# The Fourier branch of a hybrid layer on eight cores: symmetry folds moved ahead of the projection and behind the branch product

**Trace summary.** How to read it: one execution, slowest core, us unless ns; L and a number is a source line. 1 busy time by engine, 2 the same in 40 slices (tenths; PEclk the granted TensorE clock), 3 DMA queues, 4 the chain that set the end, 5 groups by cost and what they waited for, 6 DMA issues and landing times.

```text
span 4564.9 us, 65681 instructions; the slowest of 8 cores (4553.3 to 4564.9 us)
## 1 busy us (share of the span) xinstructions
PE 4388.0 (96%) x24684; PEld 2218.6 (49%) x24684; DVE 2160.5 (47%) x4356; ACT 1236.9 (27%) x2065; POOL 383.0 (8%) x377
## 2 busy tenths in 40 slices
PE   2699999999999999999999999999999999999999
PEld 1365575565655554444444444444444444444444
DVE  2724234224224245579755555555555553222544
ACT  2534234233243210037642222232232230000000
POOL 3200000000000001146300000000000000000000
PEclk9999999999999999999999999999999999999999
DMA  9635336235144237878523233233233336437553
GB/s 200 173 59 108 67 61 120 53 75 113 38 92 96 69 91 192 200 202 219 161 62 73 58 64 82 55 64 79 55 64 79 80 59 231 154 132 260 199 187 118
DMA packets 261992, 518.28 MB, mean 114 GB/s; under 512 B 61488, under 2 KB 186832, under 8 KB 238768
## 3 DMA queue, kind: packets, MB, share of 16 engines
q0 software_dynamic: 47424, 215.04, 24.2%
q1 hardware_dynamic: 164432, 261.28, 18.0%
q10 hardware_dynamic: 49824, 37.76, 3.1%
HBM read 565.91 MB, written 145.28 MB: 156 GB/s over the span
## 4 chain that ended last, share of the span: by engine, by line
PE 92%; DMA 3%; DVE 2%; ACT 1%; issue 1%; SPq 0%; DVEq 0%; POOL 0%; ACTq 0%; POOLq 0%
PE ps L2079 33%; PE ps L2275 16%; PE ps L845 12%; PE ps L1708 6%; PE ps L886 5%; PE ps L1835 5%; PE ps L914 3%; PE ps L969 3%; PE ps L824 3%; DMA wbuf<-w_ada 2%; PE ps L927 1%; PE ps L945 1%; PE ps L854 1%; DVE hT L397 1%; DMA pcol<-posemb 0%
## 5 line engine op out<-in xcount | busy, mean ns | idle before, releaser
L2079 PE MATMUL ps<-h2T_over,wu 128*128 128x512 bf16 x7040 | 1522.8, 379 | 0.0
L2079 PEld LDWEIGHTS ps<-h2T_over,wu 128*128 128x128 bf16 x7040 | 689.6, 98 | 832.0 <-issue 3.8
L2275 PE MATMUL ps<-wd,zb 128*128 128x512 bf16 x3432 | 740.9, 379 | 0.0
L2103 ACT ACTIVATE cbuf<-ps,cvT 128x512 f32<-128x512 f32 x440 | 341.8, 778 | 983.5 <-PE ps L2079 983.5
L845 PE MATMUL ps<-hT,wbuf 128*128 128x512 bf16 x2560 | 583.5, 381 | 0.0
L2275 PEld LDWEIGHTS ps<-wd,zb 128*128 128x128 bf16 x3432 | 335.8, 98 | 404.9
L2143 DVE SCALAR_TENSOR_TENSOR cbuf<-ps,cvT,cbuf 128x511 f32<-128x511 f32 x352 | 263.4, 748 | 457.6 <-ACT cbuf L2103 457.2
L845 PEld LDWEIGHTS ps<-hT,wbuf 128*128 128x128 bf16 x2560 | 245.4, 98 | 270.7 <-issue 7.0
L886 PE MATMUL ps<-hT,wbuf 128*128 128x512 bf16 x1280 | 288.9, 384 | 3.7 <-DVE hT L397 3.7
L1835 PE MATMUL ps<-wout,mxt_over 128*128 128x512 bf16 x1280 | 283.2, 380 | 4.0 <-DVE slot_over L1877 3.1
L2146 DVE SCALAR_TENSOR_TENSOR cbuf<-ps,cvT,cbuf 128x511 f32<-128x511 f32 x352 | 263.9, 750 | 38.1 <-DVE cbuf L2143 1.8
(11 more groups left out here) (253 smaller groups left out, 4037.1 us busy)
## 6 DMA issues: line engine op xcount, KB each, us to landing
zb<-z_d SPq DMA_DIRECT2D x80, 704.0 KB, 6.8
wu<-w_up POOLq DMA_DIRECT2D x44, 1024.0 KB, 8.3
wbuf<-w_in POOLq DMA_DIRECT2D x32, 1024.0 KB, 12.3
wad<-w_ada POOLq DMA_DIRECT2D x64, 512.0 KB, 6.0
z_d<-zs SPq DMA_DIRECT2D x44, 640.0 KB, 3.7
wdb_d<-w_down POOLq DMA_DIRECT2D x44, 512.0 KB, 12.1
sg_d<-sgs SPq DMA_DIRECT2D x160, 128.0 KB, 2.4
x_d<-slot_over POOLq DMA_DIRECT2D x20, 1024.0 KB, 8.7
```

Source lines behind the costliest of these rows:

```text
L2079: mm = pe.matmul(PS[b][:, :], lhsT=wus[n % NWU][:, k, (j % 2) * 128:(j % 2 + 1) * 128], rhs=h2T[tb][:, k, :], start=(k == 0), stop=(k == K ...
L2103: act.activation(out=cb[:, part, tb * 512:(tb + 1) * 512], in_=PS[up_bank(s)][:, :], func=AF.Identity, bias=cvT[:, 3, blk:blk + 1], scale= ...
L2275: mm = pe.matmul(PS[bk][:, :], lhsT=zb[u % 2][jp][:, jl, ti * 128:(ti + 1) * 128], rhs=wd[jp][:, jl, qq * 512:(qq + 1) * 512], start=(jg = ...
```

**Old kernel.**

| | us |
|---|---|
| measured time, median of 3 (4584.71 to 4589.77) | 4587.18 |
| span of the profiled execution, slowest core (cores: 4553.3 to 4564.9) | 4564.9 |
| TensorE matmul busy | 4388.0 (96%) |
| VectorE busy | 2160.5 (47%) |
| ScalarE busy | 1236.9 (27%) |
| GpSimd busy | 383.0 (8%) |
| TensorE's share of the chain that ended last | 92% |
| Granted TensorE clock, cores of the chip | 0.994 to 0.995 |

**Task.**

```python
h = _layernorm(x) * (1.0 + sc1) + sh1
p = h @ w_in
q, k, v, o, gates, fr, ga, gb = jnp.split(p, splits, axis=-1)
hm = _mlstm_bidir(...)                       # 4 heads of 256 channels
hm = jax.nn.sigmoid(o) * hm_normed
# Fourier branch: Re(2-D DFT over (positions, group channels)) per channel group
fr = fr.reshape(B, T, 4, 256)
fr = jnp.fft.fft2(fr, axes=(1, 3), norm="ortho").real.reshape(B, T, 1024)
mixed = jax.nn.sigmoid(ga) * (hm @ w_br_m) + jax.nn.sigmoid(gb) * (fr @ w_br_f)
x = _layernorm(ALPHA * x + g1 * (mixed @ w_out), ln1_g, ln1_b)
# then the SwiGLU channel mixer with a width-3 convolution
```

**Change tried.** Four things change.

1. Tokens t and T-t of hT are added (E) or subtracted (O) before the projection, in 24 pieces of up to 4 x 512 columns through a ring of five buffers; VectorE makes 18 of them and GpSimd 6. The projection weights' channel halves are likewise added and subtracted, two groups on each engine. The host reorders the projection and branch weights and splits channel 128 of each group off (`w_nyq`, one more 128-column part).
2. Of the latent tokens, the first and the second half of the folded range are combined again after the projection (`x_combine`) so that even and odd frequencies need separate tables of half the length.
3. The channel DFT works on XE, XN and XO with 129, 129 and 128 columns; the token DFT writes frE and frO for 1283 and 1282 positions and no longer the mirrored ones.
4. The branch weights' halves are added and subtracted on GpSimd. The merge makes the even and odd products ye and yo, VectorE forms direct and mirrored tokens from them, GpSimd multiplies by the second gate, VectorE by the first, and VectorE adds. The mixer output of the scan (hmT) keeps its products.

The order of the side work changes with it; the last head's end steps are now placed 8 ahead of the projection and 3, 3, 3 and 4 behind its parts.

```diff
-        for g in range(4):
-            for j in range(2):
-                for tb in range(5):
-                    yield ("x", g, j, tb), n % 4, (V, S)[n % 2]
-                    n += 1
-                    if side <= NT:
-                        yield ("side", side), None, None
-                        side += 1
-
...
+    XU = [("E", 0), ("O", 0), ("E", 1), ("O", 1), ("E", 2), ("O", 2)]
+    XW = [wbufs[jb(28)], wbufs[jb(29)], wbufs[jb(30)], wx4]
+    WE = [wad_b[:, :, :], XW[0][:, :, 0:128], XW[1][:, :, 0:128], XW[2][:, :, 0:128]]
+    WO = [XW[g][:, :, 128:256] for g in range(4)]
+    ES_FIRST, ES_AFTER = 8, (3, 3, 3, 4, 0, 0)
...
+    def fold_piece(eng, ln, hold, p):
+
+        u, q = divmod(p, 4)
+        kind, c = XU[u]
+        dst, ks, op = ring[p % NR], slice(q * 4, q * 4 + 4), (ALU.add if kind == "E" else ALU.subtract)
+        if p >= NR:
+            hold.wait_ge(*P.of(("xp", p - NR)))
+        else:
+            scan_over(hold)
+        if c == 0:
+            eng.tensor_tensor(out=dst[:, :, 0:512], in0=hT[:, ks, 1:513], in1=hT[:, ks, 2047:1535:-1], op=op).then_inc(
+                *ln.up(("fp", p)))
+        elif c == 1:
+            eng.tensor_tensor(out=dst[:, :, 0:512], in0=hT[:, ks, 1023:511:-1], in1=hT[:, ks, 1025:1537], op=op).then_inc(
+                *ln.up(("fp", p)))
...
+    def fp_line(p):
+        return G if XU[p // 4][0] == "O" and p % 2 == 0 else V
...
+    def fold_weights(eng, ln, hold, g):
+
+        if g == 3:
+            hold.wait_ge(*L_wx4.of(0))
+        else:
+            hold.wait_ge(*W[jb(28 + g)].of(("job", 28 + g)))
+        if g == 0:
+            hold.wait_ge(*P.of(("adac", 63)))
+        else:
+            hold.wait_ge(*wf_line(g - 1).of(("wof", g - 1)))
+        eng.tensor_tensor(out=WE[g], in0=XW[g][:, :, 0:128], in1=XW[g][:, :, 128:256], op=ALU.add).then_inc(
+            *ln.up(("wef", g)))
+        hold.wait_ge(*ln.now())
+        eng.tensor_tensor(out=WO[g], in0=XW[g][:, :, 0:128], in1=XW[g][:, :, 128:256], op=ALU.subtract).then_inc(
+            *ln.up(("wof", g)))
...
-            copy(out=XTP[g][j][:, :, 0:128], in_=ps[:, :, 0:128]).then_inc(*ln.up())
-            copy(out=XTP[g][j][:, :, 256:128:-1], in_=ps[:, :, 128:256]).then_inc(*ln.up(s))
+            if gg == 4:
+                hold.wait_ge(*L_wnq.of(0))
+            else:
+                hold.wait_ge(*wf_line(gg).of(("wef" if XU[u][0] == "E" else "wof", gg)))
+
+        def x_quarter(u, gg, q):
+            p, n = u * 4 + q, x_width(u)
+            hold.wait_ge(*fp_line(p).of(("fp", p)))
+            for k4 in range(4):
+                k = q * 4 + k4
+                w = wnq[:, k, :] if gg == 4 else (WE if XU[u][0] == "E" else WO)[gg][:, k, :]
+                mm = pe.matmul(PS[x_bank(gg)][:, 0:n], lhsT=w, rhs=ring[p % NR][:, k4, 0:n], start=(k == 0),
+                               stop=(k == KC - 1))
+            if q == 3 or gg == x_parts(u)[-1]:
+                mm.then_inc(*P.up())
...
+        for u in range(len(XU)):
+            if u == 0:
+                for gg in x_parts(u):
+                    x_start(u, gg)
+                    for q in range(4):
+                        x_quarter(u, gg, q)
+            else:
+                for q in range(4):
+                    for gg in x_parts(u):
+                        if q == 0:
+                            x_start(u, gg)
+                        x_quarter(u, gg, q)
+            for _ in range(ES_AFTER[u]):
+                end_step(NH - 1, side)
+                side += 1
...
+    def x_copy(act, hold, u):
+        for gg in x_parts(u):
+            own, _other = x_halves(u, gg)
+            hold.wait_ge(*P.of(("xg", u, gg)))
+            if u == 0:
+                scan_over(hold)
+            act.copy(out=own, in_=PS[x_bank(gg)][:, 0:x_width(u)]).then_inc(*S.up(("xv", u, gg)))
+
+    def x_combine(dve, hold, u, gg):
+
+        own, other = x_halves(u, gg)
+        hold.wait_ge(*S.of(("xv", u - 2, gg)))
+        hold.wait_ge(*P.of(("xg", u, gg)))
+        dve.tensor_tensor(out=other, in0=own, in1=PS[x_bank(gg)][:, :], op=ALU.add).then_inc(*V.up())
+        hold.wait_ge(*V.now())
+        dve.tensor_tensor(out=own, in0=own, in1=PS[x_bank(gg)][:, :], op=ALU.subtract).then_inc(*V.up(("xv", u, gg)))
 
     def evac_dense(eng, ln, hold, h, s, b):
...
+        for i in range(ES_FIRST):
+            end_step(NH - 1, i)
+            if i % 2 == 1:
+                fold_piece(dve, V, hold, i // 2)
+        fold_weights(dve, V, hold, 2)
+        fold_weights(dve, V, hold, 3)
+        fold_piece(dve, V, hold, 5)
+        fold_piece(dve, V, hold, 7)
+        end_step(NH - 1, 8)
+        fold_piece(dve, V, hold, 8)
+        end_step(NH - 1, 9)
+        end_step(NH - 1, 10)
+        for p in (9, 10, 11):
+            fold_piece(dve, V, hold, p)
+        for i in (11, 12, 13):
+            end_step(NH - 1, i)
+        fold_piece(dve, V, hold, 13)
+        fold_piece(dve, V, hold, 15)
+        for gg in range(4):
+            x_combine(dve, hold, 2, gg)
+        end_step(NH - 1, 14)
+        x_combine(dve, hold, 2, 4)
+        end_step(NH - 1, 15)
+        end_step(NH - 1, 16)
+        for p in (16, 17, 18, 19):
+            fold_piece(dve, V, hold, p)
+        for gg in range(3):
+            x_combine(dve, hold, 3, gg)
+        end_step(NH - 1, 17)
+        x_combine(dve, hold, 3, 3)
+        for i in (18, 19, 20):
+            end_step(NH - 1, i)
+        fold_piece(dve, V, hold, 21)
+        fold_piece(dve, V, hold, 23)
 
     def heads_over(hold):
 
...
         for s in CSTEPS:
             _c, g, i = s
...
+                hold.wait_ge(*S.of(("xv", 5, 3)))
             claim(b)
-            here, mirrored = fold_cols(i)
-            for j in range(2):
-                pe.matmul(PS[b][:, 0:257], lhsT=XT[:, g, j, here], rhs=dftc[:, j, 0, :], start=(j == 0), stop=False)
-                mm = pe.matmul(PS[b][:, 0:257], lhsT=XT[:, g, j, mirrored], rhs=dftc[:, j, 1, :], start=False, stop=(j == 1))
+            here = slice(i * 128, (i + 1) * 128)
+            pe.matmul(PS[b][:, 0:129], lhsT=XE[:, g, here], rhs=dcos, start=True, stop=False)
+            pe.matmul(PS[b][:, 0:129], lhsT=XN[:, here], rhs=dnyq[:, g, :], start=False, stop=True)
+            mm = pe.matmul(PS[b][:, 129:257], lhsT=XO[:, g, here], rhs=dsin, start=True, stop=True)
             mm.then_inc(*P.up(s))
             taken[b] = (evac, s)
 
         claim(7)
-        for sq in range(3):
-            t0 = SEQS[sq][0] + sq
-            for j in range(2):
-                pe.matmul(PS[7][:, sq * 4:sq * 4 + 4], lhsT=dftc[:, j, 0, 0:128], rhs=XT[:, :, j, t0], start=(j == 0),
...
         for g, ck in TSTEPS:
...
+                hold.wait_ge(*V.of(("call", (3, 7, 9)[ck])))
+                hold.wait_ge(*S.of(("call", (3, 7, 9)[ck])))
             claim(be)
             if ck < 2:
-                for m in range(8):
-                    mm = pe.matmul(PS[be][:, :], lhsT=AB[:, g, m, 0:128], rhs=ctl[:, m, ck * 512:(ck + 1) * 512],
-                                   start=(m == 0), stop=(m == 7))
+                for m in range(4):
+                    mm = pe.matmul(PS[be][:, :], lhsT=AB[:, g, ck * 4 + m, 0:128], rhs=(tcE, tcO)[ck][:, m, 0:512],
+                                   start=(m == 0), stop=(m == 3))
                 mm.then_inc(*P.up(("e", g, ck)))
                 claim(bo)
-                for m in range(8):
-                    mm = pe.matmul(PS[bo][:, :], lhsT=AB[:, g, m, 128:256], rhs=stl[:, m, ck * 512:(ck + 1) * 512],
-                                   start=(m == 0), stop=(m == 7))
+                for m in range(4):
+                    mm = pe.matmul(PS[bo][:, :], lhsT=AB[:, g, ck * 4 + m, 129:257], rhs=(tsE, tsO)[ck][:, m, :],
+                                   start=(m == 0), stop=(m == 3))
...
+                          in1=XN[:, 1280:1284].unsqueeze(1).to_broadcast([128, 4, 4]), op=ALU.mult).then_inc(*V.up("XNd"))
         evac_c(dve, V, hold)
...
         for g, ck in TSTEPS:
-            be, bo, n = TB[g, ck]
...
-                u0, nr = ck * 512, 512 - ck
-                ev, ov = Esb[n % NES][:], PS[bo][:, :]
-                er, orv = Esb[n % NES][:, 0:nr], PS[bo][:, 0:nr]
-                here, mirrored = slice(1 + u0, 513 + u0), slice(2047 - u0, 2047 - u0 - nr, -1)
-                out = [frT[:, 2 * g + q, here] for q in range(2)]
...
     def pool_merge(g, hold):
+        x_over(hold)
+        g.memset(frN[:], 0.0).then_inc(*G.up("frN0"))
         heads_over(hold)
 
         def load_br(cbk):
             r = cbk % 2
             if cbk >= 2:
-                hold.wait_ge(*P.of(("mf", (cbk - 1) * 5 - 1)))
+                hold.wait_ge(*P.of(("mm", cbk - 2, 4)))
             g.dma_start(out=wbr[r][:], in_=w_br[cbk]).then_inc(*BR[r].up(cbk, 16))
+
+        def fold_br(cbk):
+
+            r = cbk % 2
+            lo, hi = wbr[r][:, 8:16:2, :], wbr[r][:, 9:16:2, :]
+            hold.wait_ge(*BR[r].of(cbk))
```

(201 more changed lines are left out.)

532 lines of the change are left out of this document (280 added, 252 removed).

**After the run.** New time over old: 0.9822, so faster.

The changed kernel takes 4511.02 us (median of 4) against 4588.48 us (median of 4) for the kernel before on the same chip. The medians without them are 4509.78 and 4587.18 us; the ratio on record is 0.9822, with a 95% interval of 0.9807 to 0.9838. That is 1.8% or about 80 us. The profiled execution of before was 20 to 25 us shorter than its timed ones on this chip (a span of 4564.9 us). On three other chips the times of the kernel before lay between 4565.7 and 4572.7 us. So stages are compared in the traces, as medians of the eight cores.

The account below looks back on a forecast made before the run. TensorE was taken to bound the projection, DFTs and merge, so removed columns come off the time. Savings of 50, 20 and 45 us sum to 115 us off, giving 4472 us, with a range of 4442 to 4525 us.

Parts of the forecast that it names:

- DFTs, 20 us expected: Channel and token DFT: fewer matmul columns, with 40 evictions setting the first part; about 33 us in all, 20 saved.
- floor of 61: Fourier projection: its matmuls fall from 142 to 81 us by TensorE columns alone, 61 less.
- the 10 us for stalls: Fourier projection: VectorE's added work fits on average, but ring and order make stalls of about 10 us, leaving 50 saved.
- Merge, 45 us expected: Merge: fewer columns per output block, but some late loads and stores; 232 us taken, 45 saved.
- The floor of 217 us: Merge: an output block falls from 40960 to 32023 columns, which takes the merge from 277 to 217 us.
- the weight load that GpSimd must await: Merge: at a DMA share of up to 0.97 this load comes late at times, part of taking 232 us over 217.
- late stores: Merge: with the DMA share raised from 0.76 to 0.97, stores come late at times, part of taking 232 us.
- the 15 us for stalls: Merge: late gate loads, stores and weight loads make it 232 us instead of 217.
- The strongest way to the other side: Merge: loop of weight load, GpSimd fold, gate and VectorE sum takes 392 us, total 4590 or more; slower had chance 0.03.

**Why the prediction was right in sign and range and too high in gain.**

**The main cause.** The kernel became faster because TensorE, which was busy for all of the stretch, has fewer columns to stream. When each stage got as many columns back as had been taken away, with the other engines' new work left in, the kernel took 4607.5 us, 0.9% more than the kernel before, and the 1.8% of gain were gone. The prediction rested on this and was right in it. The forecast was 4472 us, with a range of 4442 to 4525 us and a gain of 115 us; 4511.02 us and about 80 us were measured. In the traces the three stages gave 90 us, and some 20 us were lost outside them, half of it in an output projection that was slow in this execution alone: 70 us on the median core.

**DFTs, 20 us expected, 25.9 us measured.** The step was that evictions would set the pace of the channel DFT and that the token DFT halves. It held: the channel DFT is now paced by its 40 evictions (427 ns, 0.2 us idle before them). The whole stage took 27.5 us where 33 had been allowed; this error of 6 us in the other direction hid a part of the losses below.

**Projection, 50 us expected from a floor of 61, 37.0 us measured.** The step that failed is the 10 us for stalls: the stage was 24 us above its floor. I had placed the stalls in the ring of buffers and the order of the folds. Some 10 us of idle time lie right at the start, ahead of any folded product: eight end steps (output gates of the last head) now follow the scans with no projection block between them. TensorE waited 4.4 us for VectorE's last copies of the scan and 4.3 us for the first gated block, and the granted clock averaged 0.77 over 29 us, in which 16 products of 256 columns took 3.57 us instead of 1.91. It was 0.50, the level of 1.2 GHz, from 1469.1 to 1482.6 us; it fell while TensorE waited. Before, a block of 16 wide products filled that place. The traces show what made VectorE late for both waits: it was held beside GpSimd's weight folds and first token fold. An instruction on 20 columns ahead of those copies took 3.70 us (0.18 in the other heads), and the two products of the first end step 3.56 and 4.09 us instead of 0.43; the last section has the lines. No run took these folds away from there, but with one more weight group folded behind the scans the first wait grew from 4.4 to 8.4 us. In the rest of the projection TensorE idled 7.3 us: 6.4 us for VectorE's part of the end steps and only 0.8 us for a folded piece, which is the ring's whole share. The Trainium skill, "TensorE: Matmul & The Clock Gate", section "Part 1: The HAM clock gate (the "warmup" mystery)", has 1.2 and 2.4 GHz as the array's clock after idleness and after work. The trace agrees: the granted share was 0.50 behind the wait and 1.00 in the rest of the projection.

**End of the scans, 0 expected, 8.9 us lost.** The prediction had no term for it. The 64 small conditioning products were packed into 128 of 160 places, so that their buffer could serve the Fourier weights, and TensorE waited 11.0 us instead of 0.6 for their single weight buffer. With the products spread again the scans ended 7.2 us earlier. But the projection then took 8.4 us longer, as a weight fold of GpSimd had moved behind the scans with it, so the packing pays for itself.

**Merge, 45 us expected, 27.0 us measured.** The floor of 217 us was right, and the weight load that GpSimd must await was rightly among the suspects; late stores, another, did not hold the changed kernel, as more store buffers gained nothing. The mis-sized term is the 15 us for stalls: the merge proper is 30 us above its floor, 22.5 us of idle TensorE time and some 8 us from a clock of 0.97. I had added up engine times per block (8 to 9 us for GpSimd, 10 to 11 us for VectorE, under 13.6 us for TensorE) and not followed the chain; measured were 9.9 us for GpSimd and 11.8 for VectorE, both still below 13.6. The chain runs from TensorE through ScalarE, VectorE and two gates to the fold of the next block's weights, which stands behind those gates in GpSimd's program; the load of 7 to 8 us starts only when GpSimd comes by. Leaving out the reloads alone gave a merge of 240.2 us, the folds alone 235.0, the output weights' loads 238.4, the two long GpSimd additions alone 242.9, and doubling the store buffers 250.0, where the changed kernel's was 247.0 and the same code in another run 249.5. Leaving out reloads, folds and long additions together gave 217.3 us, with 0.8 us idle and the clock at 1.00. So the main cause of the merge's loss is what these three put on GpSimd: its serial loop, and the time for which it holds VectorE. One part taken out lets the next one bind. The same loss explains why 58 us of extra columns in the merge cost only 25 us.

**The strongest way to the other side** was this very loop, at 24.5 us a block. It did bind, but at 14.4 us in a plain block (from 1739.86 to 1754.23 us on core 5), not far above TensorE's 13.6; the average over the merge was 15.6. The prediction's figure for this rival was mis-added: 392 us is 115 us above the merge of the kernel before, so with the 70 us of the other stages still saved the time would be 4587 + 115 - 70 = 4632 us, and the gain is gone at (277 + 70) / 16 = 21.7 us a block.

What stays open is how the 30 us divide between the fold's place in the order, the landing, and the blocking of VectorE told in the last section; those runs change them together. The waits at the start and in the rest of the projection are read from the trace; no run took their cause away. That the output projection's extra 9.7 us are chance is likewise read from the other executions; what set them off is not known.

**What to carry to other kernels.**

When columns are taken off a TensorE that is always busy, the gain is theirs only as far as no chain through the helpers becomes longer than TensorE's shortened block. Follow that chain once around a block, in each engine's program order; sums of busy time (here 9.9 of 13.6 us for GpSimd) don't show it. The chain suggests, though no run here tried it, that a helper that prepares the next block's weights should do so ahead of this block's late gates, and that its load should start a block earlier. If several waits sit in one loop, take them out together before judging any of them: reloads, folds and long additions were worth 7, 12 and 4 us one by one and 30 us together. And when work is moved from VectorE to GpSimd, look at the instructions that VectorE runs beside it.

**What the runs showed of the hardware that was not expected.**

A VectorE instruction with two SBUF inputs that starts beside a running GpSimd instruction lasts until that one has ended. On core 5 of the changed kernel, the timelines of VectorE and of GpSimd at the first position addition (start us, us, instruction):

```profile
1759.97 0.69 DVE L1909 TENSOR_TENSOR tm<-ps,sga_over 128x512 f32<-128x512 f32 x1 [0.35 <-PE ps L1890]
1760.58 4.87 DVE L1901 TENSOR_TENSOR mxs<-tm,ydir_over 128x512 bf16<-128x512 f32 x1
```

```profile
1760.35 4.53 POOL L1758 TENSOR_TENSOR slot_over<-slot_over,slot_over 128x2048 f32<-128x2048 f32 x1
```

The same sum took 0.68 us at 1746.20 us, with no GpSimd arithmetic beside it. Here it ended 0.6 us behind the addition's end. At the start of the projection an instruction of 0.18 us took 3.70 us and two end-step products of 0.43 us took 3.56 and 4.09 us, beside two GpSimd weight folds of 4.07 and 4.05 us and a token fold of 4.23 us:

```profile
1466.58 3.70 DVE L1429 SCALAR_TENSOR_TENSOR hrs<-hmv,hrs 128x20 f32<-128x20 f32 x1 [2.25 <-ACT hrs L1248]
1471.14 3.56 DVE L1332 TENSOR_TENSOR hn<-hn,whn 128x256 f32<-128x256 f32 x1
1474.81 4.09 DVE L1336 TENSOR_TENSOR hg<-hn,so 128x256 bf16<-128x256 f32 x1
```

```profile
1466.16 4.07 POOL L713 TENSOR_TENSOR wbuf<-wbuf 128x2048 bf16<-128x2048 bf16 x1
1470.37 4.05 POOL L716 TENSOR_TENSOR wbuf<-wbuf 128x2048 bf16<-128x2048 bf16 x1
1474.38 4.23 POOL L683 TENSOR_TENSOR fold_over<-hT 128x2048 bf16<-128x2048 bf16 x1
```

Instructions with one PSUM input kept their length, 683 ns, beside the same GpSimd work. The Trainium skill, "SBUF — State Buffer", section "SBUF: two separate sides", says that VectorE and GpSimd share one pair of SBUF ports, that the one that comes first holds it for its whole instruction, and that a VectorE instruction with two SBUF inputs needs it against a GpSimd instruction that reads SBUF. The trace agrees, with 4.87 us against 0.68. With reloads, folds and long additions gone the sums averaged 716 and 966 ns instead of 1069 and 1382. So work on GpSimd also stretches VectorE, here by about 29 us over the merge (93.0 us of sums instead of 63.6). How much of TensorE's loss comes by this way no run separates.

The other surprise is that idle time in short pieces also costs clock: on core 5, 24.7 us of it, spread over the 249.6 us of the merge, went with a mean granted clock of 0.97, and TensorE's busy time for the same products was 224.95 us instead of the 216.5 us of the run with 0.8 us idle.
